# Differential attention with its queries copied into zero-padded 128-row buffers, on eight cores

## The diff under test

Two buffers `Qp_u` and `Qp_r` of 128 partitions and four slots are zeroed once. Before each map of a differential job, VectorE copies its 32 query rows into the slot's own 32 partitions. The score product then takes all 128 rows of keys and the padded slot as its moving operand, and no row group. To make room, the Fourier channel table has no buffer of its own: it is loaded into `PT[0]` before the first pass of every stream. The convolution weights are loaded per layer, not for all layers at once, and the DMA scratch is halved.

```diff
-    nc = bass.Bass("TRN2", target_bir_lowering=False, dynamic_dma_scratch_size=8192)
+    nc = bass.Bass("TRN2", target_bir_lowering=False, dynamic_dma_scratch_size=4096)
...
+        Qp_u = sb("Qp_u", [128, 4, 512], BF16)
+        Qp_r = sb("Qp_r", [128, 4, 512], BF16)
...
-        dch = sb("dch", [128, 2, 512], BF16)
...
-        wcv = sb("wcv", [128, DEPTH, 3, 44], F32)
+        wcv1 = sb("wcv", [128, 3, 44], F32)
...
+        def PCPY(out, in_, r=(), w=()):
+            S.op("dve", lambda e: e.tensor_copy(out=out, in_=in_), r, w)
...
-        S.dma("sp", dch[:], dchb, r=["dchb"], w=["dch"])
+        dch = PT[0]
...
+        MSET(Qp_u[:], 0.0, w=[("Qp_u", i_) for i_ in range(4)])
+        MSET(Qp_r[:], 0.0, w=[("Qp_r", i_) for i_ in range(4)])
...
                         for m in range(2):
                             r0 = hh * 64 + m * 32
+                            slot = hh * 2 + m
+                            PCPY(Qp_u[r0:r0 + 32, slot, 0:nq], Qd_u[r0:r0 + 32, cch, 0:nq], r=[("Qd_u", cch)], w=[("Qp_u", slot)])
+                            if lat:
+                                PCPY(Qp_r[r0:r0 + 32, slot, 0:nq], Qd_r[r0:r0 + 32, cch, 0:nq], r=[("Qd_r", cch)], w=[("Qp_r", slot)])
                             maps.append({
-                                "K": (lambda kb, r0=r0, cch=cch: (Kd[r0:r0 + 32, cch, kb * 128:(kb + 1) * 128], (r0, 0))),
-                                "Q": (lambda kb, c0, n_, rf, r0=r0, cch=cch: (Qd_r if rf else Qd_u)[r0:r0 + 32, cch, c0:c0 + n_]),
+                                "K": (lambda kb, cch=cch: (Kd[:, cch, kb * 128:(kb + 1) * 128], None)),
+                                "Q": (lambda kb, c0, n_, rf, slot=slot: (Qp_r if rf else Qp_u)[:, slot, c0:c0 + n_]),
                                 "V": (lambda kb, h=h: vsel(Vd, h, kb)),
-                                "r": [("Kd", cch), ("Qd_u", cch), ("Qd_r", cch)], "vkey": "Vd"})
+                                "r": [("Kd", cch), ("Qp_u", slot), ("Qp_r", slot)], "vkey": "Vd"})
                         accb = attn_job(maps, kbs, DIFF_SCALE)
...
+            S.dma("sp", wcv1[:], w_convT[:, l], w=["wcv"])
...
+                S.dma("sp", PT[0][:], dchb, r=["dchb"], w=["PT0"])
                 skA = load_win_slab(l, "kv")
```

More of the change, by code:

```diff
@@ L501, in build_program @@
         S.dma("sp", gfin[:], g_finalT, w=["gfin"])
-        S.dma("sp", wcv[:], w_convT, w=["wcv"])
         lamsb = fs[1][:, :].rearrange("p (a b c) -> p a b c", a=DEPTH, b=4)
@@ L691, in pass1_tile @@
                     mm(psum[:, b, 0:512], bs[j][:, bi * 128:(bi + 1) * 128], dch[:, j, :], j == 0, j == 1,
-                       r=["dch", "bs%d" % j], w=[PS(b)])
+                       r=["PT0", "bs%d" % j], w=[PS(b)])
                 evac(AB[:, kblk0 + bi, :], psum[:, b, 0:512], w=[PS(b), ("AB", kblk0 + bi)])
@@ L869, in ffn_phase @@
                             ck = "fs%d" % part
-                            ACT(cb[:, 0:n], psum[:, b, 0:n], AF.Copy, r=["wcv"], w=[PS(b), ck], scale=wcv[:, l, 1, ch:ch + 1])
+                            ACT(cb[:, 0:n], psum[:, b, 0:n], AF.Copy, r=["wcv"], w=[PS(b), ck], scale=wcv1[:, 1, ch:ch + 1])
                             nseg = len(segs)
@@ L874, in ffn_phase @@
                             pu3 = psum[:, b, 0:n].rearrange("p (s m) -> p s m", s=nseg)
-                            STT(cb3[:, :, 1:Ls], pu3[:, :, 0:Ls - 1], wcv[:, l, 0, ch:ch + 1], cb3[:, :, 1:Ls],
+                            STT(cb3[:, :, 1:Ls], pu3[:, :, 0:Ls - 1], wcv1[:, 0, ch:ch + 1], cb3[:, :, 1:Ls],
                                 ALU.mult, ALU.add, r=["wcv"], w=[PS(b), ck])
-                            STT(cb3[:, :, 0:Ls - 1], pu3[:, :, 1:Ls], wcv[:, l, 2, ch:ch + 1], cb3[:, :, 0:Ls - 1],
+                            STT(cb3[:, :, 0:Ls - 1], pu3[:, :, 1:Ls], wcv1[:, 2, ch:ch + 1], cb3[:, :, 0:Ls - 1],
                                 ALU.mult, ALU.add, r=["wcv"], w=[PS(b), ck])
```

## The computation

```python
def _diff_joint_attention(q1s, k1s, q2s, k2s, v, lam, scale):
    n = len(k1s)
    def block(*qb):
        p1 = jax.nn.softmax(_joint_scores(qb[:n], k1s, scale), axis=-1)
        p2 = jax.nn.softmax(_joint_scores(qb[n:], k2s, scale), axis=-1)
        a = p1 - lam * p2
        return jnp.einsum('bhqk,bkhd->bqhd', a.astype(v.dtype), v)
    return _map_query_blocks(block, tuple(q1s) + tuple(q2s))
...
    # latent tokens: 2048 own keys with rotary q and k, then 512 cached keys without
    o_m = _joint_attention((q_lat, q_m), (k_lat, k_ctx),
                           jnp.concatenate([v_lat, v_ctx], axis=1), MLA_SCALE)
```

## Baseline

| what | value |
|---|---|
| time, median of 2 runs | 14464.27 us (14429.85 to 14498.69) |
| the profiled execution's own time | 14293.94 us |
| its span on the slowest core (6) | 14292.4 us |
| spans of the 8 cores | 13979.9 to 14292.4 us |
| TensorE busy | 9703.3 us (68%) |
| ScalarE busy | 5862.2 us (41%) |
| VectorE busy | 4983.4 us (35%) |
| mean granted TensorE clock, core 6 | 0.696 of full |

### Its profile

One profiled execution on the slowest core, in us unless ns is written; L12 is line 12 of the kernel. 1 busy time (PEld: TensorE's weight loads), 2 busy tenths in 40 slices (PEclk: granted clock), 3 DMA queues, 4 the chain that ended last, 5 costly groups with the idle time before them and its releaser, 6 DMA issues.

```text
span 14292.4 us, 117937 instructions; the slowest of 8 cores (13979.9 to 14292.4 us)
## 1 busy us (share of the span) xinstructions
PE 9703.3 (68%) x36668; PEld 3354.7 (23%) x37128; DVE 4983.4 (35%) x6232; ACT 5862.2 (41%) x7689; POOL 117.7 (1%) x148
## 2 busy tenths in 40 slices
PE   2246477776755777777764767787776577777788
PEld 1012111113322211112331321111332222111143
DVE  1143122224534422223543532222443443222264
ACT  1132255552333355553333344555233334555543
POOL 0000000000000000000000000000000000000000
PEclk9567666768867766766876765666776676666677
DMA  9999950004432201112442310000443221101133
GB/s 149 119 157 168 123 92 26 23 31 150 135 100 100 87 28 37 37 37 82 142 139 70 114 53 34 29 14 33 138 141 107 80 98 37 37 37 37 40 136 126
DMA packets 458445, 1187.63 MB, mean 83 GB/s; under 512 B 35968, under 2 KB 284672, under 8 KB 413504
## 3 DMA queue, kind: packets, MB, share of 16 engines
q1 hardware_dynamic: 315264, 1010.42, 21.4%
q0 software_dynamic: 142576, 169.65, 10.3%
HBM read 1233.77 MB, written 285.51 MB: 106 GB/s over the span
## 4 chain that ended last, share of the span: by engine, by line
PE 48%; DVE 15%; ACT 12%; DMA 12%; issue 8%; another core or an unknown queue 3%; DVEq 0%; SPq 0%; ACTq 0%; POOL 0%; POOLq 0%
PE psum L398 42%; DVE fs L416 7%; PE psum L400 7%; ACT PT L410 6%; DMA xw<-xs 5%; DVE fs L432 4%; DVE fs L413 2%; ACT fs L410 2%; DMA xs<-xw 2%; ACT hb L410 2%; DMA xw<-xT 1%; DMA slab<-woutb 1%; DMA slab<-wadab 1%; ACT bs L410 0%
## 5 line engine op out<-in xcount | busy, mean ns | idle before, releaser
L410 ACT ACTIVATE PT<-psum 128x1024 bf16<-128x1024 f32 (+1 forms) x3168 | 3063.0, 983 | 1269.7 <-PE psum L400 980.9
L398 PE MATMUL psum<-hb,slab 128*128 128x512 bf16 (+5 forms) x9197 | 2381.0, 413 | 461.2 <-ACT hb L410 309.9
L398 PE MATMUL psum<-PT,Vd 128*128 128x512 bf16 (+1 forms) x4080 | 1976.4, 583 | 903.5 <-ACT PT L410 866.2
L432 DVE RECIPROCAL fs<-psum 64x512 f32<-64x512 f32 x360 | 1208.0, 3356 | 3416.3 <-PE psum L398 3393.5
L410 ACT ACTIVATE hb<-xw 128x512 bf16<-128x512 f32 (+3 forms) x664 | 349.6, 593 | 3479.0 <-DMA xw<-xs 2397.6
L416 DVE SCALAR_TENSOR_TENSOR fs<-psum,wcv,fs 128x510 f32<-128x510 f32 (+3 forms) x2464 | 1615.8, 672 | 268.4 <-ACT fs L410 134.4
L398 PE MATMUL psum<-hb,mats 128*128 128x512 bf16 (+3 forms) x660 | 308.2, 521 | 1703.5 <-ACT hb L410 1692.4
L398 PEld LDWEIGHTS psum<-hb,slab 128*128 128x128 bf16 (+2 forms) x9344 | 1027.4, 111 | 1743.3 <-issue 1085.6
L413 DVE TENSOR_TENSOR fs<-xw,fs 128x512 f32<-128x512 f32 (+3 forms) x608 | 392.4, 664 | 2084.3 <-ACT fs L410 1976.4
L410 ACT ACTIVATE fs<-psum,wcv 128x512 f32<-128x512 f32 (+3 forms) x1232 | 772.4, 627 | 792.1 <-PE psum L398 409.7
L400 PE MATMUL psum<-Qd_r,Kd 32*128 32x512 bf16 x3072 | 885.5, 585 | 23.0 <-issue 23.0
(11 more groups left out here) (105 smaller groups left out, 6135.6 us busy)
## 6 DMA issues: line engine op xcount, KB each, us to landing
slab<-wupb SPq DMA_DIRECT2D x68, 2048.0 KB, 10.2
xw<-xs SPq DMA_DIRECT2D x88, 1024.0 KB, 12.1
Vm<-wupb SPq DMA_DIRECT2D x40, 2048.0 KB, 9.5
slab<-wdnb SPq DMA_DIRECT2D x56, 1408.0 KB, 6.1
Vd<-wupb SPq DMA_DIRECT2D x32, 2048.0 KB, 11.0
slab<-dftlb SPq DMA_DIRECT2D x32, 2048.0 KB, 13.4
xs<-xw SPq DMA_DIRECT2D x60, 1024.0 KB, 5.0
wadab<-w_ada POOLq DMA_DIRECT2D x24, 2048.0 KB, 123.2
```

The lines of the kernel that those rows point to most:

```text
L398: S.op("pe", lambda e: e.matmul(out, lhsT=lhsT, rhs=rhs, start=start, stop=stop), r, w, sig=stop)
L410: S.op("act", lambda e: e.activation(out=out, in_=in_, func=func, **kw), r, w)
L432: S.op("dve", lambda e: e.reciprocal(out=out, in_=in_), r, w)
```

## A guess before measuring

TensorE at half clock was taken to bound each step of a latent differential head. Clock gain against the copies' wait and low-clock starts gave +176 us in latent tiles, plus 120 us context, about +300 us: 14750 us, range 14450 to 15100.

## Timing with the edit

New time over old: 1.0314, so slower.

| what | before | with the change |
|---|---|---|
| time, median | 14375.33 us (10 runs, 14069.45 to 14505.79) | 14772.31 us (11 runs, 14565.14 to 14913.53) |
| ratio | 1 | 1.0314, 95% interval 1.02 to 1.0427 |
| span of core 3 in the profiled execution | 14042.3 us | 14325.0 us |
| mean granted clock of core 3 | 0.724 | 0.795 |

The times are medians of all runs, but the ratio and its interval are formed from the fast runs alone, without those in which one die was slowed. The change made the kernel slower by about 3%, and TensorE's clock higher. In the profiled execution before, cores 4 to 7 ran at a lower granted clock than cores 0 to 3; so the two traces are compared on core 3, where the span grew by 282.7 us.

What follows compares the result with a forecast made beforehand.

Steps and rivals of the forecast that it cites:

- The gain from the clock: Differential heads of a latent tile: clock from 0.50 to 1.00, 31.5 to 24.5 us a head, 42 us less for six.
- 8 us for heads that start at low clock: Latent tile: some 8 us more a tile, for differential heads that start at low clock after the idle time.
- The wait: Next head's QK waits for copies behind VectorE's reciprocals: 10.5 us at entry and three changes, 1.5 us at two; 45 us a tile.
- The copies were estimated at 0.35 us each: VectorE, before a differential head: four copies, an estimate of 0.35 us each, half of the 0.74 us row.
- The sum: Whole kernel: latent tiles +176 us and context heads 120 us, about +300 us; slower by over 2% had chance 0.46.
- Forecast for the latent tiles: Differential attention of the 16 latent tiles: net +11 us a tile from clock gain, wait and low-clock starts, +176 us.
- For the context, 120 us was forecast: Context: 48 heads at an estimated 2.5 us each add 120 us.
- The outlook that the exponentials would run back to back: Differential heads at full clock: about 21 us, 10 us a head less; the kernel then not slower, near 14400 us.

## Afterwards

### Why the prediction was right

**The main cause.** The change makes the kernel slower because each differential head's first scores now wait for copies that VectorE does only after the division of the head before. TensorE waited 937 us in the latent heads and 395 us in the context heads of one core. With the copies issued one head earlier, and all else as in the change, the kernel took 13850.5 us, 4% less than the kernel before (14444.92 us in that session); with the wait but without the padded scores it took 15162.73 us, 5% more. The change, with both, took 14772.31 us, ratio 1.0314 (1.02 to 1.0427).

**The gain from the clock was foreseen, and it is there.** The prediction said that padded scores would bring the differential heads from a granted clock of 0.50 to 1.00 and a head from 31.5 to 24.5 us, 42 us a tile. With the wait removed, the clock was 1.00 in the head read and that head, inside a chunk, took 24.37 us. The forecast for a whole tile was these 42 us less 8 us for heads that start at low clock, 34 us. Measured with the wait removed, the six heads of a latent tile took 177.2 us, where the kernel before took 207.5 us and the kernel with only the table, weight and scratch changes 211.3 us: 30 to 34 us gained. That this meets the forecast is partly chance: the 8 us were put down for starts behind waits that are gone here, while some heads ran at a granted clock of 0.81, one for 26.47 us, and some heads of the kernel before had full clock already. Low starts are real: with the change, in the first 6 us behind a stop, the granted clock was 0.52. The gain is that of the clock and not of the padded form: where an unpadded head of the kernel before ran at 1.00, it took 23.69 us. In the context the padding gained nothing: with the wait removed the heads of a tile took 66.5 us, before 66.1.

Most steady stretches read here stand at 2.4 GHz (1.00) or 1.2 GHz (0.50). The Trainium skill, TensorE: Matmul & The Clock Gate, What's actually happening, calls the ratio binary. The clock records of these traces show a third value beside 1.00 and 0.50, 0.81, for 3246 us on core 3 of the kernel with early copies.

**The wait was foreseen, with its place and its size.** The prediction put 10.5 us at the entry and at three of the six heads of a latent tile and 1.5 us at two, 45 us in all. With the wait but unpadded scores, the stretch from a tile's latent attention to its first differential scores took 84.3 us and the six heads 245.6 us, 329.9 us together; the kernel before took 281.7 us and the one with only the table, weight and scratch changes 289.4 us. So the wait cost 40 to 48 us a tile. The two bases differ because some heads of the kernel before had full clock, and because the latent attention of the other ran in part at 0.81. Like beside like, the wait is 8.6 us at the entry (82.8 us with the change, 74.2 before) and 34.3 us in the heads (245.6 against 211.3 us, nearly all at half clock), 43 us together. The copies were estimated at 0.35 us each; they took 0.28 us.

**The sum.** 14750 us was forecast, 14772.31 us was measured. That the two lie so close is in part luck. The forecast added 286 us to 14464.27 us, the median of two runs; the median of the ten runs beside the change is 14375.33 us, so the measured growth is 397 us by the medians and some 450 us by the ratio. The trace gives the terms. Forecast for the latent tiles was +176 us. Measured on core 3, a tile's latent attention with the wait behind it went from 74.2 to 82.8 us and its six heads from 207.5 to 213.3 us, which makes (8.6 + 5.8) x 16 = 230 us. The difference lies mainly in the kernel before: some of its heads had full clock already (a mean of 207.5 us for six heads, single tiles from 195.9 us, those nearly all at half clock 211 to 212 us), so there was less to gain than 42 us. For the context, 120 us was forecast; the same two stretches went from 22.9 to 29.9 and from 66.1 to 71.2 us in each of 8 tiles, (7.0 + 5.1) x 8 = 97 us. Together 327 us against 296 us forecast. The span of core 3 grew by 282.7 us; the other stages got shorter by some 45 us. One stretch holds it, in the first layer between the context heads and the latent attention: 906.7 us before, 840.8 us with the change. It varies between 830 and 932 us over the cores and kernels, so it cannot be put down to the change.

The timed runs lost more than the traced execution. In the 11 runs of the change, cores with a mean clock of 0.79 took 14324 to 14418 us and cores under 0.74 took 14692 to 14912 us. In the traces a lower mean clock comes with stretches at 0.81 in place of 1.00: in the kernel before, core 6 had 2508 us of it and a mean of 0.696, core 3 none and 0.724, with 7746 and 7764 us at 0.50. The padded kernel stands longer at full clock (8219 us on core 3, where the kernel before had 6038 us), so it has more to lose by that. That this is where the timed runs lost the rest is likely, but not shown: of them only the mean clocks are on record.

**What was no cause.** The table reload, the weights by layer and the smaller scratch alone gave a median of 14343.3 us beside 14444.92 us for the kernel before in the same session: no loss that can be seen. The outlook that the exponentials would run back to back and heads take 21 us did not come: at full clock, with the copies issued early, two steps took 2.34 us, of which the two exponentials took 1.94 us and ScalarE waited 0.40 us for the next scores.

**What stays open.** What it is in the padded scores that brings the full clock, the filled rows or that they no longer run side by side, was not told apart: both changed together in every run. Nor does any run show why the clock of the unpadded heads fell in the first head of one tile and in the third of another, or what set the level of 0.81.

### What to carry to other kernels

When an operand gets a new producer, look at where in that engine's queue the producer stands: a copy of 0.28 us that is ready to run but stands behind 9 us of another job's work costs 9 us, and issuing it one job earlier turned a loss of 3% into a gain of 4%. That gain came from the clock. Padding a small contraction with zeros can pay even though the scores then need nearly twice TensorE's time at a given clock (1.06 against 0.61 us for a pair), when the side-by-side form is seen to run at half clock in the trace; weigh the pair's time at the clock that each form is granted, not at one clock for both.

### What the runs showed of the hardware

The same unpadded heads did not always run at the same clock. One tile of the kernel before, core 3: the starts of its first two heads, then windows (columns as above) in the first head, in the third, and from it to the end of the sixth:

```profile
2631.51 0.60 PE L400 MATMUL psum<-Qd_r,Kd 32*128 32x512 bf16 x4
2655.20 0.60 PE L400 MATMUL psum<-Qd_r,Kd 32*128 32x512 bf16 x4
...
2636.00:2650.00 14.00, 11.43 (x52) 2.76 (x50) 3.90 (x2) 12.39 (x13) 0.00 (x0) 1.00 0.00 0
2704.00:2718.00 14.00, 14.00 (x39) 2.20 (x38) 0.00 (x0) 9.66 (x10) 0.00 (x0) 0.50 0.00 0
2700.00:2828.00 128.00, 112.49 (x299) 17.34 (x297) 27.37 (x17) 77.80 (x78) 0.00 (x0) 0.50 0.00 1
```

The first head came from the latent attention at full clock, kept it through these 14 us and took 23.69 us; the later one stood at half clock with TensorE busy in all of its window, and the clock did not come back in the rest of the tile's heads (the window to 2828.00). With the padded scores it did: behind a stop it was 0.52 in the first 6 us (the window from 3068.00 above) and 1.00 in the 23 us that followed:

```profile
3074.00:3097.00 23.00, 16.96 (x67) 5.11 (x65) 2.99 (x1) 16.95 (x17) 0.00 (x0) 1.00 0.00 0
```

The heads of that tile took 196.6 us, those of the tile before 203.2 us, and of the tile behind 211.8 us.

A third level stands in stretches that ran at 1.00 elsewhere. The same 20 us of the latent attention on core 3, in the kernel before and in the one with only the table, weight and scratch changes, and padded heads of the kernel with early copies:

```profile
2580.00:2600.00 20.00, 16.40 (x68) 5.25 (x65) 8.09 (x4) 16.34 (x17) 0.00 (x0) 1.00 0.00 0
...
2580.00:2600.00 20.00, 17.53 (x63) 5.66 (x64) 6.73 (x4) 16.01 (x17) 0.00 (x0) 0.81 0.00 1
...
1870.00:1890.00 20.00, 17.73 (x64) 5.56 (x63) 6.85 (x8) 15.98 (x17) 1.70 (x2) 0.81 0.91 123
```

At 0.81 a padded head took 26.47 us (1867.48 to 1893.95), at 1.00 it took 24.37.

At half clock a pair of unpadded scores side by side took 0.61 us, and two padded ones 1.06 us. The Trainium skill, TensorE: Matmul & The Clock Gate, Why this matters for your kernels, advises distinct row groups for small contractions, because they run concurrently. The pair's 0.61 us agrees with that, but in most of these heads it came with half the clock: 31.52 us a head side by side, 24.37 us padded and serial at 1.00. Side by side at 1.00, as in the tile above, a head took 23.69 us.
